# A two-layer hybrid block on 8 cores: the mLSTM backward pass reordered, weights loaded a stage earlier, x transposed among the modulation's parts

**Profiler page.** How to read it: one execution, slowest core, us unless ns; L and a number is a source line. 1 busy time by engine, 2 the same in 40 slices (tenths; PEclk the granted TensorE clock), 3 DMA queues, 4 the chain that set the end, 5 groups by cost and what they waited for, 6 DMA issues and landing times.

```text
span 2870.1 us, 44383 instructions; the slowest of 8 cores (2842.8 to 2870.1 us)
## 1 busy us (share of the span) xinstructions
PE 2307.2 (80%) x15253; PEld 1248.5 (44%) x15432; DVE 1719.6 (60%) x3024; ACT 1228.1 (43%) x2408; POOL 594.4 (21%) x606
## 2 busy tenths in 40 slices
PE   2487666886678979999997966677657897999998
PEld 2364443433345435555543644443324443444444
DVE  1624764568665286666668457655867527666665
ACT  1434665667475131111124456674756713111112
POOL 1312121057530040000003122102746003000000
PEclk9798997876789999999998989888669998999999
DMA  9781003000123054444303210030012123221203
GB/s 187 217 113 16 1 1 51 1 1 1 24 45 122 22 84 79 74 66 76 51 15 121 34 16 1 3 50 1 1 24 45 34 86 59 45 45 30 44 16 118
DMA packets 103493, 144.88 MB, mean 50 GB/s; under 512 B 8296, under 2 KB 73192, under 8 KB 103280
## 3 DMA queue, kind: packets, MB, share of 16 engines
q0 software_dynamic: 76752, 85.18, 19.6%
q1 hardware_dynamic: 26528, 56.86, 5.8%
HBM read 199.94 MB, written 27.26 MB: 79 GB/s over the span
## 4 chain that ended last, share of the span: by engine, by line
PE 50%; DVE 16%; issue 11%; ACT 11%; DMA 6%; POOL 5%; POOLq 0%; DVEq 0%; ACTq 0%; SPq 0%
PE ps L984 15%; PE ps L952 15%; PE ps L917 6%; ACT W_PTa L1715 4%; DMA Y_wm<-w_mod 2%; PE ps L759 2%; PE ps L443 2%; POOL X_C L1787 1%; DVE Wz_syb L1215 1%; PE ps L405 1%; DVE Y_ntmp L1041 1%; PE ps L742 1%; DMA W_wx<-w_in 1%; DVE Wz_su L1286 1%; ACT X_mh L1584 1%
## 5 line engine op out<-in xcount | busy, mean ns | idle before, releaser
L952 PE MATMUL ps<-H_hT,Y_wu 128*128 128x512 bf16 (+1 forms) x2258 | 483.6, 370 | 16.0 <-POOL H_hT L1917 7.9
L984 PE MATMUL ps<-Y_hid,Y_wd 128*128 128x512 bf16 (+1 forms) x2258 | 480.8, 368 | 15.7 <-DVE X_xT L1410 11.7
L1740 ACT ACTIVATE Y_rl<-ps 128x512 f32<-128x512 f32 (+1 forms) x288 | 162.4, 573 | 685.3 <-PE ps L952 675.0
L1410 DVE SCALAR_TENSOR_TENSOR X_xT<-ps,C_modp,X_xT 128x512 f32<-128x512 f32 (+1 forms) x576 | 402.0, 718 | 43.4 <-PE ps L984 5.6
L1386 DVE TENSOR_TENSOR Y_hid<-Y_rl 128x512 bf16<-128x512 f32 (+1 forms) x288 | 195.5, 685 | 278.6 <-ACT Y_rl L1740 278.5
L952 PEld LDWEIGHTS ps<-H_hT,Y_wu 128*128 128x128 bf16 x2304 | 227.0, 99 | 262.7 <-issue 19.2
L984 PEld LDWEIGHTS ps<-Y_hid,Y_wd 128*128 128x128 bf16 x2304 | 224.6, 98 | 259.8 <-issue 19.2
L917 PE MATMUL ps<-Y_yT,H_wo 128*128 128x512 bf16 (+1 forms) x850 | 179.9, 372 | 3.3 <-DVEq L385 2.5
L1463 ACT ACTIVATE W_nsq<-X_xT 128x4096 bf16<-128x4096 f32 (+1 forms) x19 | 63.5, 3344 | 204.2 <-PE ps L405 126.1
L1715 ACT ACTIVATE W_PTa<-ps 128x1024 bf16<-128x1024 f32 x160 | 147.9, 1065 | 3.0 <-PE ps L891 2.7
L1927 POOL DMA_DIRECT2D Y_wu<-w_up x16 | 14.2, 889 | 605.4 <-PE ps L917 353.2
(11 more groups left out here) (268 smaller groups left out, 4172.1 us busy)
## 6 DMA issues: line engine op xcount, KB each, us to landing
xs_scratch<-X_xT SPq DMA_DIRECT2D x8, 2048.0 KB, 12.3
X_xT<-xs_scratch SPq DMA_DIRECT2D x8, 2048.0 KB, 19.9
Y_wu<-w_up POOLq DMA_DIRECT2D x16, 1024.0 KB, 10.6
Y_wd<-w_down POOLq DMA_DIRECT2D x16, 1024.0 KB, 12.8
Y_wm<-w_mod POOLq DMA_DIRECT2D x12, 1024.0 KB, 16.8
W_wm<-w_mod POOLq DMA_DIRECT2D x12, 1024.0 KB, 8.1
Y_xin<-x SPq DMA_DIRECT2D x16, 512.0 KB, 9.0
W_mw<-w_in POOLq DMA_DIRECT2D x8, 1024.0 KB, 11.2
```

The costliest lines, as they stand in the source:

```text
L952: mm = pe.matmul(ps[fc][:, 0:n], lhsT=wu[sl % 2][:, k, fc * 128:(fc + 1) * 128], rhs=hT[:, k, s0:s0 + n], start=k == 0, stop=k == 7)
L984: mm = pe.matmul(ps[4 + c % 4][:, 0:n], lhsT=wd[sl % 2][:, fc, c * 128:(c + 1) * 128], rhs=hid[step % 2][:, fc, 0:n], start=fc == 0, stop= ...
L1410: dve.scalar_tensor_tensor(out=xT[:, c, s0:s0 + n], in0=ps[4 + c % 4][:, 0:n], scalar=modp[l][:, 40 + c, j:j + 1], in1=xT[:, c, s0:s0 + n] ...
L1740: act.activation(out=rl[fc][:, 0:n], in_=ps[fc][:, 0:n], func=AF.Relu)._wait_ge(*at("f_up", l, step, fc)).then_inc(*sig("f_rl", l, step, fc))
```

**Timings so far.**

| | us |
|---|---|
| median of 3 runs | 2877.0 |
| lowest and highest of them | 2874.1, 2992.3 |
| the profiled execution | 2872.07 |
| its span on the slowest core (core 4) | 2870.1 |
| spans of all cores | 2842.8 to 2870.1 |

**Computes.**

```python
mod_l = jnp.split((s_lat @ w_mod[layer] + b_mod[layer])[:, None, :], 6, axis=-1)
ul = modulate(rms_norm(x, norm1_g[layer]), mod_l[0], mod_l[1]) @ w_in[layer]
...
def mlstm_mixer(...):            # both directions, states carried from chunk to chunk
    ...
    def finish(h, p):
        h = rms_norm(h, norm_g.reshape(ML_HEADS, ML_HEAD_DIM)).reshape(bsz, n, ML_WIDTH)
        return (h * jax.nn.sigmoid(p['ml_o'].astype(f32))).astype(p['ml_o'].dtype)
    ...
    out_l = finish(h_lat[0] + h_lat[1], pl)
```

**Modification.** Five parts:

1. Backward pass. On TensorE Q now comes before N0 and O behind it; N1 of a step and the state's increment stand at the head of the next step; the transpose of an output comes two steps later. On ACT qT and the state copy come before `mh`, and the sigmoid behind it; `yT` is one plain copy. DVE makes `mkw` at the head of a step, and `mout` behind `qw`. GpSimd multiplies the sigmoid by the gain and by `mh` (`pool_m_u`); `mh` has two buffers for it.
2. `wx` has a place over `C0s` and is loaded in the backward pass at block 6; `wa` has one of its own in the SSD stage and is loaded in its backward pass at block 4. To that end `C0s`, `qk` and other tiles change places.
3. In the first stage x is transposed first, and modulation part 0 to 3 follows block 3, 5, 7 and 9. Blocks 8 and on use eight buffers, four of which lie over `wm0` and `wm1`. Norm products start behind tile 2, two tiles at once. The gate weights are loaded behind the second norm tile.
4. Modulation parts 4 to 11 are multiplied in the forward pass behind blocks 3, 5, ... 17 into `ps[3]`; their sum and scale on DVE come behind that pass.
5. SP takes no part in the meets; it waits for the others' at the end of attention only.

The diff, cut to its core:

```diff
-    xin = [RY.place(f"xin{i}", [128, D], F32, 16384 + 4096 * i) for i in range(4)]
+    xin = [RY.place(f"xin{i}", [128, D], F32, 16384 + 4096 * i) for i in range(4)] + [RY.place(f"xin{i + 4}", [128, D], F32, 4096 * i) for i in range(4)]
...
+        return tb % 4 if tb < 8 else (tb - 4) % 8
...
-    wx = RW.take("wx", [128, 8, 768], BF16)
+    wx = RX.place("wx", [128, 8, 768], BF16, gate_mark + 5216)
+    RW.cur = 12288
...
+    MOD_AFTER = (3, 5, 7, 9)
...
             for tb in blocks_of(idx):
-                pe.wait_ge(*at(f"ld_x{tb % 4}", tb))
+                pe.wait_ge(*at(f"ld_x{x_buf(tb)}", tb))
...
+                if tb in MOD_AFTER:
+                    fg = MOD_AFTER.index(tb)
+                    pe.wait_ge(*at(f"ld_wm0{fg}", fg))
+                    if fg >= 2:
+                        pe.wait_ge(*at("mod_add", 0, fg - 2))
+                    pe_mod(pe, 0, fg, wm[fg], ps[6 + fg % 2])
...
+            if l == 0 and c % 2 == 1 and c > 1:
+                fg = 4 + (c - 3) // 2
+                pe.wait_ge(*at(f"ld_wm0{fg % 2}", fg))
+                pe_mod(pe, 0, fg, wm[fg % 2], ps[3][:, 8 * (fg - 4):8 * (fg - 3)])
...
+            if s > 0:
+                pe_m_dC(pe, l, 1, n - 1, rev[n - 1], mkw[(NB - 1 + n - 1) % 2])
+                pe_m_back(pe, l, s - 1)
+            if s > 0:
+                pe.wait_ge(*at("m_dt", l, s - 1, 1))
+            elif l == 0:
+                pe.wait_ge(*at("mod_add", 0, 11))
+            pe_m_L(pe, l, s, 0, c)
+            if s >= 1:
+                pe.wait_ge(*at("m_qw", l, min(s + 1, ns - 1), 1))
+            if s >= 2:
+                pe_m_tr(pe, l, s - 2)
+            if s >= 1 and n < NB - 1:
+                pe.wait_ge(*at("m_th", l, s - 1))
+                pe_m_KT(pe, l, 1, n, c)
...
-            if s > 0:
-                pe.wait_ge(*at("m_dt", l, s - 1, 1))
-            pe_m_L(pe, l, s, 0, c)
             if g < ns:
-                pe.wait_ge(*(at("m_kw", l, 1, n) if s > 0 else at("m_wr", l, 1, 0)))
-                pe_m_W(pe, l, g, 0)
                 pe.wait_ge(*(at("m_y", l, s - 2) if s >= 2 else at("m_qw", l, s + 1, 1)))
                 pe_m_W(pe, l, g, 1)
-            if n < NB - 1:
-                pe_m_dC(pe, l, 1, n, c, mkw[(NB - 1 + n) % 2])
             pe.wait_ge(*at("m_dt", l, s, 0))
             pe_m_L(pe, l, s, 1, c)
 
-            if s == 0:
-                pe.wait_ge(*at("ld_mw1", l, 1))
+            pe.wait_ge(*(at("m_kw", l, 1, n) if n < NB - 1 else at("m_th", l, s - 1)))
             if g < ns:
-                pe.wait_ge(*at("m_wr", l, g, 0))
-            else:
-                pe.wait_ge(*(at("m_kw", l, 1, n) if n < NB - 1 else at("m_th", l, s - 1)))
-            for k in range(8):
-                mm = pe.matmul(ps[0][:, :], lhsT=hT[:, k, c * 128:(c + 1) * 128], rhs=mw[1][:, k, :], start=k == 0, stop=k == 7)
-            mm.then_inc(*sig("m_O", l, s))
+                pe.wait_ge(*at("m_wr", l, 1, 0))
+                pe_m_W(pe, l, g, 0)
+                pe.wait_ge(*at("m_wr", l, g, 1))
+                pe_m_Q(pe, l, g)
...
             pe_m_N(pe, l, s, 0, c, c)
+            if s == 0:
+                pe.wait_ge(*at("ld_mw1", l, 1))
             if g < ns:
-                pe.wait_ge(*at("m_wr", l, g, 1))
-                pe_m_Q(pe, l, g)
-            pe.wait_ge(*at("m_PT", l, s, 1))
...
+                pe.wait_ge(*at("m_wr", l, g, 0))
+            for k in range(8):
+                mm = pe.matmul(ps[0][:, :], lhsT=hT[:, k, c * 128:(c + 1) * 128], rhs=mw[1][:, k, :], start=k == 0, stop=k == 7)
+            mm.then_inc(*sig("m_O", l, s))
+        pe_m_back(pe, l, ns - 1)
+        for s in (ns - 2, ns - 1):
+            pe_m_tr(pe, l, s)
...
+    def pe_m_back(pe, l, s):
+        rev, off = m_order(l)
+        n = s + off
+        pe.wait_ge(*at("m_PT", l, s, 1))
+        pe.wait_ge(*at("m_h0", l, s))
+        if n > 0:
+            pe.wait_ge(*at("m_cb", l, 1, n - 1))
+        pe_m_N(pe, l, s, 1, rev[n], n)
...
     def pe_m_tr(pe, l, s):
+        pe.wait_ge(*at("m_out", l, s))
+        if s > 0:
+            pe.wait_ge(*at("m_y", l, s - 1))
...
     def dve_m_end(dve, l, s):
 
-        dve.wait_ge(*at("m_ss", l, s))
-        dve.tensor_tensor(out=msq[:], in0=mth[s % 2][:], in1=mh[:], op=ALU.mult)._wait_ge(*at("m_sg", l, s)).then_inc(*sig("m_u", l, s))
-        dve.wait_ge(*at("m_u", l, s))
         if s >= 2:
...
+            if s > 0 and n < NB - 1:
+                dve_m_kw(dve, l, 1, n, c, mkw[(NB - 1 + n) % 2])
...
             dve.tensor_tensor(out=mPT[1][:], in0=ps[2][:, :], in1=mDT[1][:], op=ALU.mult)._wait_ge(*at("m_dt", l, s, 1)).then_inc(*sig("m_PT", l, s, 1))
-            if s > 0:
-                dve_m_end(dve, l, s - 1)
             dve_m_den(dve, l, s, 0)
             if s + 2 < ns:
                 dve_m_qw(dve, l, s + 2)
+            if s > 0:
+                dve_m_end(dve, l, s - 1)
...
+            if idx == 2:
+                dve_mod_end(dve, 0, g12, 0)
+                dve.wait_ge(*at("mod_g", 0, 0))
+                dve_norm_t(dve, 0, 1, 0)
             if idx >= 2:
-                dve_norm_t(dve, 0, 1, idx - 2)
-        for i in (3, 4):
-            dve_norm_t(dve, 0, 1, i)
+                dve_norm_t(dve, 0, 1, idx - 1)
...
         rev, off = m_order(l)
         c = rev[s + off]
-        for h in range(4):
-            if h == 0:
-                act.wait_ge(*at("m_tr", l, s))
-            y = act.activation(out=yT[:, h, c * 128:(c + 1) * 128], in_=pb[1][:, h * 128:(h + 1) * 128], func=AF.Copy, scale=convp[:, 24 + h:25 + h])
-        y.then_inc(*sig("m_y", l, s))
+        act.copy(out=yT[:, 0:4, c * 128:(c + 1) * 128], in_=pb[1][:, 0:512].rearrange("p (h t) -> p h t", h=4))._wait_ge(*at("m_tr", l, s)).then_inc(*sig("m_y", l, s))
 
...
             if s > 0:
                 act.wait_ge(*at("m_PT", l, s - 1, 1))
             act.activation(out=mDT[1][:], in_=ps[3][:, :], func=AF.Exp)._wait_ge(*at("m_L", l, s, 1)).then_inc(*sig("m_dt", l, s, 1))
+            if g < ns:
+                act_m_wr(act, l, g, 0)
             if s > 0:
                 act_m_rs(act, l, s - 1)
-            if n < NB - 1:
...
         for n in range(1, off):
             pool_m_cm(pool, l, 1, n, rev[n])
         for s in range(ns):
             n = s + off
+            if s > 0:
+                pool_m_u(pool, l, s - 1)
             if 0 < n < NB - 1:
                 pool_m_cm(pool, l, 1, n, rev[n])
             if s > 0:
-                pool.wait_ge(*at("m_out", l, s - 1))
-            pool.tensor_tensor(out=msq[:], in0=mh[:], in1=mh[:], op=ALU.mult)._wait_ge(*at("m_h", l, s)).then_inc(*sig("m_sq", l, s))
+                pool.wait_ge(*at("m_ss", l, s - 1))
+            pool.tensor_tensor(out=msq[:], in0=mh[s % 2][:], in1=mh[s % 2][:], op=ALU.mult)._wait_ge(*at("m_h", l, s)).then_inc(*sig("m_sq", l, s))
+            if rev[n] == 6:
+                pool.wait_ge(*at("m_N", l, s, 0))
+                pool.dma_start(out=wx[:], in_=win_v[l][:, :, OFF_XBC:OFF_XBC + 768]).then_inc(*dma("ld_wx", l))
+        pool_m_u(pool, l, ns - 1)
+    def pool_m_u(pool, l, s):
+        pool.tensor_tensor(out=mth[s % 2][:], in0=mth[s % 2][:], in1=rv(RV_MLG, 512), op=ALU.mult)._wait_ge(*at("m_sg", l, s)).then_inc(*sig("m_ug", l, s))
+        pool.wait_ge(*at("m_ug", l, s))
+        pool.tensor_tensor(out=mth[s % 2][:], in0=mth[s % 2][:], in1=mh[s % 2][:], op=ALU.mult)._wait_ge(*at("m_h", l, s)).then_inc(*sig("m_u", l, s))
 
     def pool_s_hd(pool, l, d, n, c):
 
...
+                pool.dma_start(out=wa[:], in_=win_v[l][:, :, OFF_AQ:OFF_AQ + 768]).then_inc(*dma("ld_wa", l))
 
...
-                sp.wait_ge(*at("x_tr", tb - 4, 1))
-            sp.dma_start(out=xin[tb % 4][:], in_=src).then_inc(*dma(f"ld_x{tb % 4}", tb))
+            if 8 <= tb < 12:
+                sp.wait_ge(*at("mod_mm", 0, (tb - 8) // 2))
+            elif tb >= 4:
+                sp.wait_ge(*at("x_tr", tb - 8 if tb >= 12 else tb - 4, 1))
+            sp.dma_start(out=xin[x_buf(tb)][:], in_=src).then_inc(*dma(f"ld_x{x_buf(tb)}", tb))
```

144 lines of the change are left out of this document (59 added, 85 removed).

**Outcome.** The edit saved 4.6% of the run time.

The changed kernel takes 2744.0 us in the median of 4 runs (2737.6 to 2876.5), the kernel before on the same chip 2875.6 us. The ratio is 0.9542, 95% interval 0.9512 to 0.9572; runs in which a die ran at a lower clock are left out of every ratio here. The profiled execution took 2743.42 us on its slowest core, core 0 (span 2741.8): 128.7 us less than that of before, where 115 were forecast. The total lies near the forecast because two terms missed in opposite directions.

| part | forecast | measured, us | mean of the cores |
|---|---|---|---|
| backward steps, both layers | -54 | -79.8 | -79.9 |
| ends of the two passes | +2 | -4.8 | -4.8 |
| `wx` early | -15 | -16.4 | -9.6 |
| `wa` early | -23 | -24.8 | -24.8 |
| layer 0's gates stage | -23 | -22.3 | -20.7 |

A forecast was written before the change was run, and what follows sets the result against it. Stages where TensorE waits were to gain, the backward step being bound by a ring of waits between engines. Terms -54+2-15-23-23+5-7 = -115 took 2872.1 to 2757, stated as 2760 us; range 2722 to 2812, chance 0.85.

The forecast's parts named there:

- Early weights: Conv and attention projections: waits for wx and wa go, -15 us (12 to 16) and -23 us (20 to 26).
- Gates stage: Layer 0's gates stage: becomes as long as layer 1's once modulation moves out, -23 us (20 to 24).
- Backward pass: mLSTM backward steps, both layers: reordering shortens a step to 9.2 us, -54 us; the passes' ends add +2.
- The walked ring of 8.7: New backward step: longest chain of waits from Q to exp of W, 7.9 us, 8.7 with crossings between PE and ACT.
- the surplus of 0.5 us: Backward step: mean over the timeline's step, from a sometimes lower clock, kept at 0.5, giving 9.2 us.
- Rival C: Backward steps: upper clock throughout, 8.8 us a step, and the start gains 15; total 2735 us; chance 0.12.
- A: Whole kernel: the main forecast, all terms as summed, 2760 us; chance 0.55.
- B: Backward step: gains little, 10.1 us or more, ring closed elsewhere; 2786 us, at no gain 2811; chance 0.25.
- E: Backward pass: TensorE granted 1.2 GHz throughout, step 13.7 us, total 2901; decided from a mean of 12.8; chance 0.03.
- rival D: Backward step: GpSimd's products and mout stretch each other, +0.4 us per step, total 2773 us; chance 0.05.
- Forward pass: Layer 0's forward pass: modulation parts mostly not hidden, plus 1 for late loads, +5 us (0 to 10).
- Start: First stage: x first, norm tile 0 starts at 65, gates at 126 against 133, -7 us (-15 to +4).

The follow-up runs named there:

- late_loads: The changed kernel with wx and wa loaded only when their stages begin: ratio to the kernel before 0.9677, steps of 8.36 us.
- query_late: The changed kernel with Q and O back on their old sides of N0 and qT behind mh: ratio to the kernel before 1.0006, steps of 12.64 us.
- old_start: The changed kernel with the first stage of the kernel before, parts 4 and 5 still loaded in the gates stage: ratio to the kernel before 0.9521.
- keys_first: The changed kernel with mkw of the next step ahead of the sum of mh on DVE: ratio to the kernel before 0.9539, steps of 8.37 us.
- four_buffers: old_start with four modulation part buffers, parts 4 and 5 loaded behind norm tile 2, 6 and 7 in the gates stage: ratio to the kernel before 0.9487.
- parts_split: The changed kernel with modulation parts 4 to 7 multiplied in the gates stage, 8 to 11 in the forward pass: ratio to the kernel before 0.9528.
- loads_off_meets: four_buffers with parts 4 to 6 loaded in the gates stage and 7 to 11 in the forward pass, none during meets: ratio to the kernel before 0.9502.

**Why the prediction came out, point by point.**

- **Early weights.** Right, in place and size: 41 us measured on the slowest cores (34 in the mean of all) and 39 by late_loads, 38 forecast.
- **Gates stage.** Right: 39.65 us, inside the 38 to 40 that was named.
- **Backward pass.** The mechanism was right, the size was not: -85 instead of -52, and beyond the lower bound of 8.8 us. The walked ring of 8.7 stands against 8.33 in the timeline; the surplus of 0.5 us for a clock "now and then" lower was kept from the old pass, and it is this that failed: in the new pass the clock was at 1.00 and 0.97, and the mean step is the timeline's. Rival C named that, with 8.8 us a step and 2735 us, which lies nearer to the 2744 measured than the 2760 of A; but it had the start gain 15 us where it gained 2. Rivals B (10.1 us or more) and E (12.8 or more) did not come; what E describes, a ring that TensorE's lower clock makes longer, is what query_late shows, with 12.64 us at a clock of 0.78. That the ring closes also over the denominators and `mkw` I did not see; it cost nothing since it is as long.
- **What held the gain.** I gave 0.69 us to the product taken from DVE and 0.54 to `yT`. The runs give 0.20 and 0.82 us a step, 0.35 of the latter through TensorE's lower clock; the other 1.58 of 2.60 us are the order, and a piece of it has no price of its own (query_late).
- **`mout` and contention (rival D).** Its price did not come, its mechanism is there. `mout` took 0.68 us in the median of 34, and 0.80 to 1.45 in the five that ran beside GpSimd's decay. In the step above the decay ends at 300.05 and `mout` starts at 300.02, and the two products, 1.27 us each as the prediction had it, run beside DVE work that reads no two tiles of SBUF (`mPT`, the row sum, the state's sum). The rule on shared interfaces (the Trainium skill, "GPSIMD Engine Reference", section "Key points"), by which GpSimd contends with DVE instructions that have two SBUF inputs, agrees with these rows; it costs next to nothing here because the order keeps the two apart.
- **Forward pass.** The step that failed is "That leaves 7.7, and a load of W_mod in a quiet queue takes 8.1: I add 1". I compared one load's time with its notice, but two buffers mean two loads in one queue, which moved 6.51 MB in 53 us, 8.5 us for a part of 1.05 MB, while TensorE wanted one every 5.2. +15.5 on the slowest core, +11.6 in the mean, not +5; without the loads +0.2.
- **Start.** Forecast 126, measured 131.0 (130.4 in the mean; 127.8 to 131.4 in ten profiles of this first stage). The term that failed is the rate of the loads: part 3 was multiplied at 68.7, not 64; from there to the gates it took 62 us, about the 61 of the sum. And the order of x was taken for the cause of a gain where it costs 1 to 5 us (old_start).
- **Errors that cancel.** 33 us too little for the backward pass, 15 too little cost for forward pass and start. That the total came out only 14 us off is luck; the table by stage shows what it hides.

**What to carry to other kernels.**

Count a queue's work in megabytes over the stretch in which they are wanted, not the latency of one load: a buffer pair cannot give back what the queue does not move, and an idle queue a stage earlier is where the time lies. In a ring over four engines price each ring to its end before an edit; a chain nearly as long takes over (keys_first), and a longer ring can also bring TensorE's lower clock, which makes it longer still (query_late). Before a drain or barrier, look at what the engine's own queue has in flight.

**What the runs showed of the hardware.**

- GpSimd's drain at a meeting lasted until its own loads had landed: 8.19 us in four_buffers, and 4.4 us of TensorE's time on core 0 of parts_split (2.9 in the mean). All sixteen of these stages began within 0.9 us of the landing. With no load in flight it took 1.71 us from the last norm product to the next stage's first issue (loads_off_meets).
- 1 MB loads in GpSimd's queue took 8.1 us in the median of the twelve of layer 1, 12.8 us when two were in flight in the forward pass, and 20.2 us in the median of the two in four_buffers' first stage, where SP's queue moved 3.04 MB beside them.
- A DVE product with two inputs in SBUF (`mout`), 0.68 us, took 0.92 and 1.45 us beside 0.37 and 0.91 us of a GpSimd instruction; one with an input in PSUM (`mPT`) took the same 0.68 to 0.69 beside GpSimd's products in 31 of 34 steps.
- Cores of one chip were granted different clocks for the same stage of one execution: 0.70 and 0.71 on two of them, 0.77 to 0.79 on the six others, where the two had 0.81 for 108 and 113 us and the six never had that value.
